# Position mixing with both weight halves in one 256-column operand, VectorE adding the halves

## What was changed

Four PSUM banks in two pairs take the place of four single ones. For each chunk, the high half of `v` is loaded once, and one matmul moves both halves of the mixing weights past it, 256 columns into two column halves; the low half of `v` then meets the high weights in a matmul of 128 columns, as before. VectorE takes the two column halves out with two operations instead of one; the second reads what the first wrote. The high half of the gated product is made by ScalarE instead of VectorE, and VectorE's subtraction for the low half comes after both groups of a pair. TensorE waits for the eviction two groups back instead of four.

```diff
+        def mixed_halves(g):
+            return bank(2 + 2 * (g % 2), 2).rearrange("p (t h c) -> p t h c", h=2, c=P)
...
-                if g >= 4:
-                    pe.wait_ge(s_sgv, g - 3)
+                if g >= 2:
+                    pe.wait_ge(s_sgv, g - 1)
+                c = slice(g * P, (g + 1) * P)
                 for t in range(NT):
-                    ins = mm3(pe, bank(2 + g % 4)[:, t * P:(t + 1) * P], (vr[:, 0, t, g * P:(g + 1) * P], vr[:, 1, t, g * P:(g + 1) * P]),
-                              (wsr[:, 0, g, :], wsr[:, 1, g, :]), t == 0, True, skip_group_check=True)
+                    both = mixed_halves(g)[:, t, :, :]
+                    pe.matmul(both, vr[:, 0, t, c], wsr[:, :, g, :], start=t % 2 == 0, stop=False, skip_group_check=True)
+                    ins = pe.matmul(both[:, 0, :], vr[:, 1, t, c], wsr[:, 0, g, :], start=False, stop=True, skip_group_check=True)
...
+            def gated_hi(g):
+                act.wait_ge(s_grw, g + 1)
+                act.activation(ugh[:, g, :], rtm[:, g % 2, :], ACT.Copy).then_inc(s_uhi, 1)
+
             for m in range(2, KD):
                 u_gelu(m - 2)
                 hi(U0["cgu"] + m)
-            u_gelu(KD - 2)
+                for g in SPATIAL_BEHIND.get(m - 1, ()):
+                    if g == KD - 2:
+                        u_gelu(g)
+                    gated_hi(g)
             u_gelu(KD - 1)
+            gated_hi(KD - 1)
...
             def gated(g):
                 dve.wait_ge(s_spa, g + 1)
                 dve.wait_ge(s_bs2, 1)
-                b4 = bank(2 + g % 4).rearrange("p (t c) -> p t c", c=P)
+                if g >= 2:
+                    dve.wait_ge(s_r, R0["ug"] + g - 1)
+                halves = mixed_halves(g)
                 m4 = rtm[:, g % 2, :].rearrange("p (t c) -> p t c", c=P)
                 row = bsb[:, g:g + 1, :].to_broadcast([P, NT, P])
-                dve.scalar_tensor_tensor(m4, b4, par[:, C_LNG + g:C_LNG + g + 1], row, ALU.mult, ALU.add).then_inc(s_sgv, 1)
+                gain = par[:, C_LNG + g:C_LNG + g + 1]
+                chain(dve.scalar_tensor_tensor(m4, halves[:, :, 1, :], gain, row, ALU.mult, ALU.add))
+                dve.scalar_tensor_tensor(m4, halves[:, :, 0, :], gain, m4, ALU.mult, ALU.add).then_inc(s_sgv, 1)
                 dve.wait_ge(s_sgv, g + 1)
                 dve.wait_ge(s_gu, g + 1)
-                chain(dve.tensor_tensor(rtm[:, g % 2, :], uf[:, g, :], rtm[:, g % 2, :], ALU.mult))
-                split(ugh[:, g, :], ugl[:, g, :], rtm[:, g % 2, :], s_r)
+                dve.tensor_tensor(rtm[:, g % 2, :], uf[:, g, :], rtm[:, g % 2, :], ALU.mult).then_inc(s_grw, 1)
+
+            def gated_lo(g):
+                dve.wait_ge(s_uhi, g + 1)
+                dve.tensor_tensor(ugl[:, g, :], rtm[:, g % 2, :], ugh[:, g, :].bitcast(F32), ALU.subtract).then_inc(s_r, 1)
...
                 for g in SPATIAL_BEHIND.get(m, ()):
                     gated(g)
+                for g in SPATIAL_BEHIND.get(m, ()):
+                    gated_lo(g)
```

More of the change, by code:

```diff
@@ L454, in build @@
         s_wsr = sem("position_weights_split")
+        s_grw = sem("spatial_gate_rows_done")
+        s_uhi = sem("gated_hi_done")
         s_spa = sem("positions_mixed")
```

## The computation

```python
def _chunk_gating_mixer(h, w_in, ln_g, ln_b, w_s, b_s, w_out):
    uv = jax.nn.gelu(h @ w_in, approximate=False)
    u, v = jnp.split(uv, 2, axis=-1)
    v = _layer_norm(v, ln_g, ln_b)
    v = v.reshape(B_, nc, CHUNK, GATE_GROUPS, GATE_GROUP_DIM)   # nc=4, 128, 8, 128
    w = jnp.where(causal[None], w_s, 0.0)
    mixed = jnp.einsum('gts,bnsgc->bntgc', w, v) + b_s.T[None, None, :, :, None]
    return (u * mixed.reshape(B_, S_, GATE_WIDTH)) @ w_out
```

## Where the time went without the edit

| what | value |
|---|---|
| time, median of 3 runs | 1908.88 us (1908.15 to 1909.41) |
| the profiled execution: time, span in the trace | 1909.14 us, 1907.0 us |
| granted TensorE clock, mean | 0.997 |
| TensorE matmul busy | 1891.7 us (99%) |
| VectorE busy | 1124.5 us (59%) |
| ScalarE busy | 621.6 us (33%) |
| chain of waits that ended last, share of TensorE | 94% |

### One profiled run, no edit

The page is one execution under the profiler, slowest core; times in us unless marked ns, Lnnn a source line. Parts: engine busy times, 40 slices in busy tenths (PEclk is TensorE's granted clock), DMA queues, the critical chain, the costliest instruction groups (busy, mean ns, idle before and its releaser), DMA issues.

```text
span 1907.0 us, 24356 instructions
## 1 busy us (share of the span) xinstructions
PE 1891.7 (99%) x9040; PEld 1557.7 (82%) x9040; DVE 1124.5 (59%) x1443; ACT 621.6 (33%) x844; POOL 130.7 (7%) x125
## 2 busy tenths in 40 slices
PE   8999999999999999999999999999999999999998
PEld 6888888888888888888888888888888888888886
DVE  7777767766676434675642354356766786324532
ACT  5313233344343233324322222323333343222221
POOL 0011002300000011002000000100000020000000
PEclk9999999999999999999999999999999999999998
DMA  4222222332333333222332533222222123332231
GB/s 165 70 75 89 78 67 78 100 100 94 94 98 99 100 110 122 89 78 81 111 99 91 140 97 101 91 89 74 78 71 73 58 82 111 100 100 94 94 100 66
DMA packets 55420, 176.47 MB, mean 93 GB/s; under 512 B 5875, under 2 KB 12291, under 8 KB 55340
## 3 DMA queue, kind: packets, MB, share of 16 engines
q1 hardware_dynamic: 48272, 170.82, 27.8%
q10 hardware_dynamic: 7068, 4.50, 1.0%
HBM read 172.09 MB, written 2.13 MB: 91 GB/s over the span
## 4 chain that ended last, share of the span: by engine, by line
PE 94%; DVE 3%; ACTq 1%; ACT 1%; issue 0%; DMA 0%; DVEq 0%; SPq 0%
PE ps L499 30%; PE ps L501 29%; PE ps L500 29%; PE ps L897 1%; PE ps L507 1%; PE ps L926 1%; ACTq L1262 1%; PE ps L909 1%; DVE wlo L1351 1%; PE ps L927 0%; PE ps L739 0%; DVE yr L1366 0%; PE ps L940 0%; DMA raw<-wst 0%; DVE gate_a L1601 0%
## 5 line engine op out<-in xcount | busy, mean ns | idle before, releaser
L499 PE MATMUL ps<-xhi,whi 128*128 128x512 f32 x1576 | 627.3, 398 | 2.4 <-DVE xlo L1357 1.7
L501 PE MATMUL ps<-xlo,whi 128*128 128x512 f32 x1576 | 614.4, 390 | 0.0
L500 PE MATMUL ps<-xhi,wlo 128*128 128x512 f32 x1576 | 614.0, 390 | 0.0
L1351 DVE TENSOR_TENSOR wlo<-raw,whi 128x1024 fp32r<-128x1024 f32 x317 | 407.4, 1285 | 235.9 <-ACT whi L1063 235.4
L1063 ACT ACTIVATE whi<-raw 128x1024 fp32r<-128x1024 f32 x317 | 333.7, 1054 | 593.9 <-PE ps L501 534.8
L499 PEld LDWEIGHTS ps<-xhi,whi 128*128 128x128 f32 x1576 | 296.0, 188 | 69.6 <-issue 4.0
L501 PEld LDWEIGHTS ps<-xlo,whi 128*128 128x128 f32 x1576 | 295.8, 188 | 63.4
L500 PEld LDWEIGHTS ps<-xhi,wlo 128*128 128x128 f32 x1576 | 296.2, 188 | 59.8 <-issue 1.9
L499 PE MATMUL ps<-mh,whi 128*128 128x512 f32 x512 | 199.3, 389 | 0.0
L500 PE MATMUL ps<-mh,wlo 128*128 128x512 f32 x512 | 199.2, 389 | 0.0
L501 PE MATMUL ps<-mh,whi 128*128 128x512 f32 x512 | 199.2, 389 | 0.0
(11 more groups left out here) (318 smaller groups left out, 1986.7 us busy)
## 6 DMA issues: line engine op xcount, KB each, us to landing
raw<-wst SPq DMA_DIRECT2D x317, 512.0 KB, 3.5
h<-xT SPq DMA_DIRECT2D x8, 256.0 KB, 5.9
out<-h SPq DMA_DIRECT2D x8, 256.0 KB, 2.1
oP<-oB ACTq DMA_DIRECT2D x16, 66.0 KB, 2.2
bias_a<-bias_rows ACTq DMA_DIRECT2D x4, 256.0 KB, 8.8
bias_b<-bias_rows ACTq DMA_DIRECT2D x4, 256.0 KB, 9.1
wsf<-wsT ACTq DMA_DIRECT2D x1, 512.0 KB, 3.3
bsb<-bs ACTq DMA_DIRECT2D x1, 512.0 KB, 4.2
```

Of the source, the lines that this page charges most:

```text
L499: pe.matmul(o, w[0], x[0], start=first, stop=False, **kw)
L500: pe.matmul(o, w[1], x[0], start=False, stop=False, **kw)
L501: return pe.matmul(o, w[0], x[1], start=False, stop=done, **kw)
L1351: dve.tensor_tensor(wlo[:, n % SLOTS, :], raw[:, n % 2, :], whi[:, n % SLOTS, :].bitcast(F32), ALU.subtract).then_inc(s_split, 1)
```

## Measured

Change in run time: -0.17%.

| what | before | after |
|---|---|---|
| time, median of 22 runs each | 1908.28 us (1907.39 to 1909.41) | 1905.07 us (1904.09 to 1906.16) |
| ratio, 95% interval | | 0.9983 (0.9977 to 0.9989) |
| the profiled execution: time, span | 1909.14, 1907.0 us | 1904.61, 1902.4 us |
| TensorE matmul busy | 1891.7 us | 1888.1 us |
| VectorE busy | 1124.5 us | 1127.0 us |

The kernel is 3.2 us faster. The last line of the table is the one to read: the two traces reach the first mixed group at the same time, and 3.44 us lie between them when `cgout` begins. TensorE's timeline of the kernel after shows where; this is group 7, as in the earlier trace rows.

What follows compares the result with a forecast made beforehand. TensorE was taken to bound the kernel: eight groups shortened by 0.37 us give 3.0 us, with a little for better overlap 3.2 us, VectorE's lag staying hidden. Forecast 1905.7 us, between 1903.9 and 1908.4.

Steps and rivals of the forecast that it cites:

- That TensorE bounds the kernel here: From the first mixed group on, TensorE's matmuls follow without a wait and VectorE idles 2.9 us, so savings reach the end.
- The size of the saving: Mixed groups on TensorE: 0.92 us each in place of 1.29, so eight groups give back 3.0 us.
- a possible better overlap: Short matmuls behind long ones in mixed groups might cost less; little taken, making the expected gain 3.2 us.
- a hopeful case: Mixed groups: each short matmul behind a long one costs only 0.06 us, a group 0.72 us, the gain 4.6 us.
- VectorE's lag: Mixing stage: VectorE gets 0.32 us more per group, about 1 us per two-group stage, lagging one or two us, hidden.
- How much room there is: Mixing stage: TensorE needs an eviction only about a stage later; gated tiles are read after 36 matmuls, some 8 us.
- the prediction's strongest way to the other side: VectorE sets the pace through paired banks, three two-group stages stretch 0.3 us each: 1911 us; slower by over 0.2%: 0.09.

## Looking back

### Why the prediction came true

The forecast was 1905.7 us, between 1903.9 and 1908.4; the kernel took 1905.07 us against 1908.28 us before.

**The main cause.** TensorE spends 0.87 us in place of 1.29 us on a mixed group, because eight pairs of a weight load and a matmul do the work of twelve: one matmul moves both halves of the mixing weights, 256 columns, past one loaded operand. Over eight groups this is 3.4 us, and the distance from the first mixing matmul to the next layer's first matmul shrank by 3.44 us, from 32.77 to 29.33. With three matmuls of 128 columns for each chunk put back alone, and everything that the change does on VectorE and ScalarE kept, that distance was 32.77 us again and the kernel took 1908.37 us, ratio 1.0000 to the kernel before.

**That TensorE bounds the kernel here.** Right. The trace before had its matmuls one behind another and VectorE waiting for it in this stage, 2.9 us in front of four of the six operations that take a unit of `u` out of PSUM, and the saved time reached the end: 3.44 us in the stage, 3.2 us in the medians.

**The size of the saving.** The prediction took 0.11 us behind a narrow matmul (128 columns) and 0.12 us behind a wide one (256), so 0.92 us for a group and 3.0 us in all, with 0.2 us added for a possible better overlap. Measured were 0.87 us and 3.4 us: the right mechanism, the term 0.4 us too small. That 3.2 us were forecast and 3.2 us came out in the medians is closer than this working earned: the 0.2 us was a guess that made up half of what was missing, and the rest is within the spread of the runs. One pair of a wide and a narrow matmul costs 0.23 us, as the sum of 0.12 and 0.11 had it. But the two terms of the difference were not alike: the 1.29 us hold a first step of only 0.06 us, which a group gets behind a matmul of 512 columns, and the 0.92 us hold no such bonus, though the new groups get it too (their first step is 0.11 us, the later ones behind a wide matmul 0.17). Four steps of 0.23 us less the 0.06 are the 0.87 us that were measured. The second group of a pair has no matmul of 512 columns in front of it: it took 836.25 - 834.91 = 1.34 us before and 834.10 - 833.18 = 0.92 us after, again 0.42 us less.

**Why the cost does not go by columns.** The prediction weighed a hopeful case too, 0.06 us behind every narrow matmul with 0.12 us behind every wide one, 0.72 us for a group, and took little of it. This was judged rightly: the step of 0.06 us came true behind every narrow matmul, and the wide one's step grew by as much, while the weight loads kept starting every 0.11 to 0.12 us. With both matmuls of a chunk widened to 256 columns, one third more columns and the same eight loads, a group took 0.96 us, 0.12 us for each pair, and the stage grew by only 0.29 us. If columns had to be paid for at 0.057 us for each 128 (a quarter of the 0.23 us step of a matmul of 512), it would have grown by 1.8 us. So the pair of load and matmul sets the pace here up to 256 columns. That within the pair it is the load is the reading of the evenly spaced loads; no run has fewer loads with the same matmuls.

The Trainium skill, "TensorE: Matmul & The Clock Gate", section "LDWEIGHTS (loading the stationary operand)", gives a load as its columns divided by 1.2 in nanoseconds, 107 ns for 128 columns. The trace agrees by the distance between the starts of loads, 0.11 us; each lasts 0.19 us in the records, as they overlap. The Trainium skill, "TensorE: Matmul & The Clock Gate", section "Back-to-back issue gap", gives a sustained spacing of about 81 ns at 128 columns and 131 ns at 512. Here the spacings are 0.11 and 0.23 us, and the measurement decides.

**VectorE's lag.** The prediction had VectorE 0.32 us longer for each group by its operations, about 1 us for a unit of `u` with two groups with the waits, so that it would lag by one or two microseconds, hidden. The lag and its being hidden came true: VectorE takes 7.75 us for such a unit against TensorE's 7.32, it takes up the last unit of `u` 1.9 us after TensorE is done with it (849.01 against 846.72 + 0.39 us), and TensorE has no new wait. The 1 us was too much: before, VectorE took 8.18 us with 0.65 us of waiting for TensorE, that is 7.53 us without it, and it grew to 7.75 us only. From the first eviction to the next unit of `u` it needs 5.74 us in place of 5.23, 0.5 us more, but its wait for the high weights shrank from 0.46 to 0.18 us, and ScalarE's copies of a pair are ready when VectorE comes to them.

**How much room there is.** Here the prediction was loose: it said that TensorE needs an eviction only about a stage later. That is the distance from TensorE's last matmul of a group to its next use of the same banks, and not what VectorE's lag leaves of it. The bank pair of group 4 is full at about 834.1 us and group 6 starts at 840.50 us, 6.4 us later; but the eviction of group 4 ends at 838.48 + 0.75 = 839.23 us, 1.3 us before. Read the same way, 1.7 us are left in front of group 4, 2.6 in front of group 5 and 2.2 in front of group 7. With the high halves made by VectorE as before, the 1.3 us were used up: TensorE waited there, and the stage was 0.47 us longer. With one more eviction of 0.78 us for each group it waited 2.66 us, in front of groups 4 and 6, the two with the least room, and the kernel took 1908.90 us, the gain gone. So the prediction's strongest way to the other side, VectorE setting the pace through the paired banks, was a real one, only not at this load. Its price of 1911 us was too high: it had VectorE's unit 0.3 us longer than the 8.18 us of before, and it is 0.43 us shorter. The other end of the stage has more room: the last low half is done at 853.26 us, and its tile's turn comes 36 matmuls of 0.23 us after 847.82 us, at about 856 us.

**What stays open.** The intervals of the kernels' times are about 1.7 us wide on either side in the experiments and 1.2 us in the main comparison, so the smaller terms, the 0.3 us of the form with all matmuls wide and the 0.5 us of the move to ScalarE, are read from the traces alone, one trace each. Whether the load alone sets the pace of a pair, and why the granted clock fell behind the long wait, no run separates.

### What to carry to other kernels

Cost a short matmul by the distance between starts, and compare it with the load that goes with it: where the step is nearly the same, here 0.11 us at 128 and 0.12 us at 256 columns, putting two operands that meet the same loaded operand side by side saves a whole step for each pair. The price is paid elsewhere, in an addition of the halves and in twice the accumulator space, so look up the tightest wait for that space, not the typical one, and know by how much it is met. An engine that runs slower than the critical one for a few units does no harm as long as its lag leaves some room in front of the first wait that sees it (1.3 us here); both numbers stand in the timeline.

### What the runs showed of the hardware that had not been expected

- With one more eviction for each group, a wait of 1.77 us of TensorE was followed, 1.3 us after it ended, by a stretch of 3.6 us at a granted clock of 0.53; it cost 1.6 us on top of the wait. The waits of 0.31, 0.32, 0.23 and 0.57 us in this stage of the traces were followed by no such stretch.
- Alternating 256 and 128 columns, the steps between matmuls are 0.17 and 0.06 us, not 0.12 and 0.11, while the loads start every 0.11 to 0.12 us: the sum goes with the loads, but a single step does not tell it. Steps have to be summed over a whole pattern.
- Eight short matmuls at the very end of the program took 1.16 us or 2.07 us in executions of nearly the same program, as the granted clock had fallen before them or not; it moves single spans by 0.9 us here, more than a quarter of this change's gain.
